# Two transformer blocks with routed experts: the down panels of the routed stages issued by ScalarE

### What is the reference?

```
# first routed stage: 16 experts, width 512
for e in range(N_EXPERTS):
    h = jax.nn.silu(t @ w1[e]) * (t @ w3[e])
    out = out + combine[:, e:e + 1] * (h @ w2[e])
...
# second routed stage: 8 experts, width 3584
for e in range(N_EXPERTS_2):
    y = y + dense_gate[..., e:e + 1].astype(h.dtype) * swiglu(h, w_gate[e], w_up[e], w_down[e])
# swiglu: (silu(h @ w_gate) * (h @ w_up)) @ w_down
```

### Which lines change?

In the two routed stages, in the main pass, SyncE leaves out the down panels from the fifth panel of a stage on. ScalarE issues each of them itself, after its copy of the third chunk of the panel that follows the one whose slot is refilled, and waits for the same count of rests as SyncE did before. Its load goes through ScalarE's queue and raises the same semaphore of the slot. Gate and up panels stay with SyncE.

```diff
+    def by_scalar(f, lane, g, side):
+        return f["routed"] and lane is f["main"] and side == "D" and g >= len(f["slots"])
...
         def unit_loads(f, n, lane, u):
...
                     wait = (lane.chunk_lo, lane.c0 + 4 * (g - held + 1))
+                if by_scalar(f, lane, g, side):
+                    continue
                 load(slot_of(f, g), KT * f["pairs"][p], source(f, n, u, side, p), wait, lane.full)
...
+        def load_down(f, lane, u, q):
+            g = nth_panel(f, u, q[1], q[2]) + len(f["slots"]) - 1
+            order = panel_order(f)
+            if q[3] != 2 or lane is not f["main"] or g >= len(order) * f["n"]:
+                return
+            side, p = order[g % len(order)]
+            if not by_scalar(f, lane, g, side):
+                return
+            act.wait_ge(chunk_lo, f["c0"] + 4 * (g - len(f["slots"]) + 1))
+            act.dma_start(slot(slot_of(f, g), 1, KT * f["pairs"][p])[:, 0, :],
+                          down_source[0](f, feeds.index(f), g // len(order), side, p)).then_inc(slot_full[slot_of(f, g)], 16)
...
                     if u or lane is not f["main"] or count[q] >= f["early"]:
                         split_chunk(f, lane, q, u)
+                    if f["routed"]:
+                        load_down(f, lane, u, q)
```

More of the change, by code:

```diff
@@ L1101, in mod_cols @@
         return tile[:, at:at + 1]
+    down_source = []
     block = ctx.enter_context(nc.Block())
@@ L1132, in source @@
             return cols(gate_w if side == "G" else up_w, c0, width)
+        down_source.append(source)
         def unit_loads(f, n, lane, u):
```

### What did one profiled run look like?

How to read it: one execution, slowest core, us unless ns; L and a number is a source line. 1 busy time by engine, 2 the same in 40 slices (tenths; PEclk the granted TensorE clock), 3 DMA queues, 4 the chain that set the end, 5 groups by cost and what they waited for, 6 DMA issues and landing times.

```text
span 2074.3 us, 27372 instructions
## 1 busy us (share of the span) xinstructions
PE 2039.3 (98%) x10870; PEld 1742.1 (84%) x10870; DVE 1773.6 (86%) x2190; ACT 1437.8 (69%) x1741; POOL 57.4 (3%) x81
## 2 busy tenths in 40 slices
PE   9999999999999999999999999999999999999997
PEld 8889999988888877888898888888888888888886
DVE  4786877779999877778779999999999999999998
ACT  4567455557888656444647888888888888788884
POOL 0000000000000000000000000000000000000000
PEclk9999999999999999999999999999999999999999
DMA  8754786579999844687627999999999999999993
GB/s 347 309 225 165 300 321 249 203 294 400 381 383 373 342 158 165 261 336 268 268 77 310 390 371 393 359 395 378 377 388 371 388 358 398 380 377 383 381 412 127
DMA packets 57690, 661.84 MB, mean 319 GB/s; under 512 B 6608, under 2 KB 7632, under 8 KB 16208
## 3 DMA queue, kind: packets, MB, share of 16 engines
q1 hardware_dynamic: 44656, 593.64, 73.1%
q0 software_dynamic: 10672, 59.26, 7.6%
q10 hardware_dynamic: 2224, 7.08, 0.9%
HBM read 648.41 MB, written 11.54 MB: 318 GB/s over the span
## 4 chain that ended last, share of the span: by engine, by line
PE 87%; DVE 7%; DMA 3%; ACT 2%; issue 1%; SPq 0%; DVEq 0%; ACTq 0%; POOLq 0%
PE psum L2906 60%; PE psum L2620 15%; PE psum L2597 3%; DVE stage_lo L2251 3%; PE psum L3109 2%; PE psum L2576 1%; PE psum L2532 1%; DMA arena<-back 1%; DMA mixer_tiles<-c_in 1%; DMA back<-y_tok,to_row 1%; DVE ring_split L1919 1%; DMA ring<-w_in_in 0%; DVE ring L1778 0%; PE psum L2966 0%; PE psum L2871 0%
## 5 line engine op out<-in xcount | busy, mean ns | idle before, releaser
L2251 DVE TENSOR_TENSOR stage_lo<-ring,stage_hi 128x1024 fp32r<-128x1024 f32 (+1 forms) x718 | 851.8, 1215 | 52.3 <-ACT stage_hi L1629 35.0
L1629 ACT ACTIVATE stage_hi<-ring 128x1024 fp32r<-128x1024 f32 (+1 forms) x718 | 743.5, 1055 | 187.8 <-PE psum L2906 184.2
L2906 PE MATMUL psum<-stage_hi,x_hi 128*128 128x512 f32 (+1 forms) x1344 | 528.7, 393 | 1.7 <-DVE stage_lo L2251 1.7
L2906 PE MATMUL psum<-stage_hi,x_lo 128*128 128x512 f32 (+1 forms) x1344 | 521.1, 388 | 0.0
L2906 PE MATMUL psum<-stage_lo,x_hi 128*128 128x512 f32 (+1 forms) x1344 | 519.9, 387 | 0.0
L2906 PEld LDWEIGHTS psum<-stage_hi,x_lo 128*128 128x128 f32 x1344 | 252.3, 188 | 53.1
L2906 PEld LDWEIGHTS psum<-stage_hi,x_hi 128*128 128x128 f32 x1344 | 252.5, 188 | 52.3 <-DVE stage_lo L2251 2.6
L2906 PEld LDWEIGHTS psum<-stage_lo,x_hi 128*128 128x128 f32 x1344 | 252.8, 188 | 49.1
L2251 DVE TENSOR_TENSOR stage_lo<-mixer_tiles,stage_hi 128x1024 fp32r<-128x1024 f32 x216 | 258.1, 1221 | 13.9 <-ACT stage_hi L1629 9.1
L2620 PE MATMUL psum<-mixer_split 128*128 128x256 f32 x1288 | 261.7, 284 | 2.3 <-DVE mixer_split L1953 1.8
L2906 PE MATMUL psum<-stage_hi,h_hi 128*128 128x512 f32 x656 | 258.1, 393 | 1.5 <-DVE h_lo L2465 1.5
(11 more groups left out here) (326 smaller groups left out, 2086.7 us busy)
## 6 DMA issues: line engine op xcount, KB each, us to landing
ring<-moe_w_gate_in SPq DMA_DIRECT2D x42, 2048.0 KB, 9.7
ring<-moe_w_up_in SPq DMA_DIRECT2D x42, 2048.0 KB, 9.7
ring<-moe_w_down_in SPq DMA_DIRECT2D x42, 2048.0 KB, 9.8
ring<-w_in SPq DMA_DIRECT2D x36, 2048.0 KB, 10.8
ring<-w_in_in SPq DMA_DIRECT2D x15, 2048.0 KB, 9.6
mixer_tiles<-moe_w_up_in SPq DMA_DIRECT2D x14, 2048.0 KB, 10.1
mixer_tiles<-moe_w_down_in SPq DMA_DIRECT2D x14, 2048.0 KB, 9.8
mixer_tiles<-moe_w_gate_in SPq DMA_DIRECT2D x14, 2048.0 KB, 10.0
```

The lines of the kernel that those rows point to most:

```text
L1629: act.activation(chunk_view(stage_hi, f, side, p, c), chunk_source(f, u, side, p, c), ACT.Copy)\
L2251: dve.tensor_tensor(chunk_view(stage_lo, f, side, p, c), chunk_source(f, u, side, p, c), chunk_view(stage_hi, f, side, p, c).bitcast(F32), ...
L2906: ins = pe.matmul(dst, a, b, start=start, stop=stop)
```

### What were the times without the change?

| | before |
|---|---|
| time, median of 3 runs | 2074.75 us (2072.71 to 2075.85) |
| the profiled execution: its time | 2076.07 us |
| its span | 2074.3 us |
| TensorE busy | 2039.3 us (98%) |
| VectorE busy | 1773.6 us (86%) |
| ScalarE busy | 1437.8 us (69%) |
| granted clock, mean | 0.997 |
| chain of waits, share on TensorE | 87% |
| hardware queue q1 (SyncE's loads) | 593.64 MB |
| hardware queue q10 | 7.08 MB |

### Did it help?

The kernel needs nearly the same time, 0.15% more.

| | before | after |
|---|---|---|
| time, median of 18 runs each | 2074.88 us | 2078.47 us (2076.45 to 2080.5) |
| ratio | | 1.0015, 95% interval 1.0009 to 1.0021 |
| span of the profiled execution | 2074.3 us | 2078.5 us |
| TensorE busy | 2039.3 us | 2042.3 us |
| queue q10 (ScalarE's) | 7.08 MB | 158.08 MB |

The change made the kernel slower by 3.6 us, with an interval of 1.9 to 4.4 us (0.0009 and 0.0021 of 2075).

A forecast was written before the change was run, and what follows sets the result against it. TensorE was taken to set the pace in the routed stages, with nothing removed from it and nothing added. With +0.5 us for the stages' ends the forecast was 2075.3 us, range 2072.5 to 2080.5.

The forecast's parts named there:

- within 0.2%: Whole kernel: the time stays within 0.2% of the kernel before; chance 0.76.
- The mechanism of the steady part: Middle of the routed stages, 1300 to 1500 us: TensorE busy for all 200.00 us, later down loads covered by slack.
- TensorE sets the pace, nothing is to be gained.: Routed stages: TensorE busy 200.00 of 200 us, so only moving a load can't shorten them; nothing removed, nothing added.
- An issue costs ScalarE 0.33 us, and the wait for the rests is over.: 72 down issues on ScalarE, 24 us in all, fit its idle time; VectorE's rests should already be done.
- The panel is asked for 3.3 us later, 2.8 us of slack are left.: Mid-stage down panel: first copy 12.6 us after the new issue, landing 9.8 us, so 2.8 us left.
- the 1 to 3 us that were set aside: Down panel's slack: the next gate load, now beside it in another queue, may take 1 to 3 us.
- ScalarE's lead over TensorE: Routed stages: ScalarE runs some stages ahead of TensorE, which covers a first lateness of that size.
- +0.5 us for the stages' ends.: Ends of the routed stages: the only time added in the forecast sum, 0.5 us.
- The strongest way to the other side: each down panel lands past its copy, 0.5 us per panel, 2111 us.: Shared DMA engines make 72 down panels late, TensorE loses 36 us; slower by over 0.2% had chance 0.17.

### Why was the prediction right, and which term it mis-sized?

The prediction was 2075.3 us in a range of 2072.5 to 2080.5, and "within 0.2%" as the likeliest case; measured were 2078.47 us and a ratio of 1.0015 (1.0009 to 1.0021). The mechanism of the steady part was right. The loss came at a place that the prediction did not look at, and the range held it because it reached 5.2 us above the forecast, not because this place was foreseen; the interval's upper end even lies just past 0.2%.

**The main cause of the measured slowdown.** In the last unit of the first routed stage a 1 MB load (`arena<-back`, the rows that the other units wrote) runs on GpSimd's queue while weights stream in. With a down load beside it in ScalarE's queue, it lands in 19.1 us instead of 16.8. VectorE waits for it 5.2 us instead of 2.9. Meanwhile it makes no rests (the panel less its rounded copy, which TensorE's products read), and the stage ends 2.4 us later. With only the one down load that runs beside the rows given back to SyncE, the stage ended 1.9 us sooner again. With the same late issue moments in SyncE's own queue the kernel took 2075.84 us beside 2075.92 of the kernel before; with the issues one chunk sooner in ScalarE's queue it took 2080.03 beside the same 2075.92. And with VectorE's addition of the rows moved four chunks later, so that it waits for nothing, the kernels with and without the change reached the end of that stage within 0.04 us of each other (474.68 and 474.72 us from the same point in the first block).

**"TensorE sets the pace, nothing is to be gained."** Right. From 1300 to 1500 us it is busy for 200.00 us in both kernels, and the second routed stage up to its last unit takes 1205.29 us before and 1205.37 after.

**"An issue costs ScalarE 0.33 us, and the wait for the rests is over."** Right in the steady part: an issue takes 0.34 us there and the third copy starts after its usual 0.29 us of waiting for TensorE. Elsewhere ScalarE does wait at its issues: 1.3 us in all near the start of the first routed stage and 1.5 near that of the second, and, where VectorE stands, 3.1 us at its next down issue. The last cost nothing more, as VectorE's work behind its addition kept the same pace in both kernels (10.95 us from the addition to the same later instruction).

**"The panel is asked for 3.3 us later, 2.8 us of slack are left."** The size was off, the outcome right. The issue goes out with the start of the third copy and not behind it, so the delay is 2.2 us (15.9 less 13.7 us from issue to first use). The landing grew from 9.8 to 11.0 us, at the lower end of the 1 to 3 us that were set aside (in the four other kernels where ScalarE issues these loads it was 10.1 to 10.8), and 2.7 us are left in the middle. Three of the 56 loads still came late, by 0.6 to 1.0 us, and ScalarE's lead over TensorE covered that, as the prediction said.

**"+0.5 us for the stages' ends."** This is the term that failed: it measured 2.4 us, all of it at the end of the first routed stage. The prediction looked at the panels' own deadlines in the steady part and took the ends as a round number. It didn't ask which other loads are in flight there, and who waits for them. The wait of VectorE for the rows (2.9 us) stood in the trace of before. It had already used up TensorE's lead: with a wait of 2.0 us (the kernel with the change in the second stage alone) TensorE was busy for 100.00 of the 100 us from 600 on, with 2.9 us for 99.76. From there a longer wait came through at full length: 2.3 us more wait, 2.4 us later at the stage's end.

**"The strongest way to the other side: each down panel lands past its copy, 0.5 us per panel, 2111 us."** It didn't happen: three of 56 were late in the second routed stage, and TensorE lost nothing there.

**What stays open.** The traces account for 2.4 us, the medians differ by 3.6, and 2.4 lies inside the interval of 1.9 to 4.4. Whether the other 1.2 us are chance isn't settled: three kernels with loads by ScalarE whose traces lose about 0.5 us or nothing by the end of the first routed stage have ratios of 1.0003 to 1.0005, each with an interval that holds 1. The profile after also loses 2.0 us before that stage, up to 384 products of the first block at 250.98 us before and 253.01 after. In that stretch the change does nothing yet, and the granted clock was 0.88 from 66 to 80 us where the kernel before had 1.00. This point lies between 250.98 and 253.56 us in the eight traces: at 251.85 in a kernel whose down loads are all ScalarE's, and at 253.50 in one whose loads are all SyncE's, in an execution of 2078.42 us of a kernel with a median of 2075.84. So the 2.0 us aren't put down to the change. But both kernels built from the kernel before have it by 251.80 and five of the six built from the changed one at 253.01 or later, so a small effect of the program's layout isn't ruled out.

Why a load in ScalarE's queue makes the row load land later isn't shown either. The Trainium skill, "DMA: Bandwidth & Descriptors", section "Queues, rings and completion order", says that each DMA engine goes round-robin between the queue rows it has work for, a packet at a time. The landing times would fit a smaller share for the row load: 16.3 to 17.5 us in five kernels with one weight queue beside it, 18.6 to 19.4 in three with two. But the traffic of the kernel after doesn't show a smaller share: 9.5 us after its issue the row load had moved 0.95 MB, against 0.53 MB in the kernel before, and it was its last 0.1 MB that came late. So no run here shows that this rule is the cause.

### What carries over to other kernels?

Moving loads to a second issuing queue brought hardly more bandwidth here (377 GB/s before and 381 after in the middle of the second routed stage), and the one that lost was a load in a third queue (16.8 to 19.1 us). Before moving loads to another queue, list the waits for loads of all other queues, and look first at those that already end an engine's lead; here one wait of 2.9 us out of a span of 2074 was all of the loss that the traces can place. A wait can be made harmless by moving the instruction that waits to a later place in its engine's program. VectorE's addition four chunks later did that for the change (ratio 1.0003 instead of 1.0015), though on the kernel before it moved the time by nothing that the runs can show (ratio 1.0000).

### What did the runs show of the hardware?

In the kernel after, the slowing of the row load (q0, GpSimd's queue; q1 is SyncE's and q10 ScalarE's) is a matter of its last packets. DMA queues from 677 to 683 us (packets, MB, share of 16 engines):

```profile
q10 hardware_dynamic: 67, 1.10, 42.9%
q0 software_dynamic: 242, 0.95, 38.5%
q1 hardware_dynamic: 49, 0.54, 21.2%
```

and from 688 to 692.6 us, where the load lands:

```profile
q1 hardware_dynamic: 136, 1.97, 100.3%
q0 software_dynamic: 8, 0.02, 1.3%
```

and in the kernel before from the row load's issue at 671.4 to 680.9 us:

```profile
q0 software_dynamic: 129, 0.53, 13.5%
```

By 683 us, 9.5 us after its issue, the row load had moved 0.95 MB, more than the 0.53 MB of the kernel before at the same distance, and still it took 2.3 us longer: the last 0.1 MB took over 9 us. The last 0.02 MB had 1.3% of the engines' time, less than one of sixteen engines, and in this stretch ScalarE's queue moved next to nothing. The kernel in which ScalarE issues one chunk sooner had another course. Its queues from 672 to 681.9 us:

```profile
q0 software_dynamic: 123, 0.50, 12.4%
```

There the row load moved as much as in the kernel before by this distance, and it still landed only after 19.4 us. In both kernels the early rate of the load says nothing of when it lands. Which engine lagged, and why, isn't shown here.

The row loads of the second routed stage lengthened too, and no wait of a computing engine for them shows in the traces of before and after. Time to landing of the two (us min/median/max), before:

```profile
L1295 POOL DMA_DIRECT2D arena<-back x2: 747/754/761, 1952.2 to 1953.0; - x2
...
DMA to landing us min/median/max: 16.2/22.0/27.9
```

and after:

```profile
L1305 POOL DMA_DIRECT2D arena<-back x2: 747/754/761, 1957.7 to 1958.5; - x2
...
DMA to landing us min/median/max: 18.8/26.4/34.1
```

The longer of the two took 27.2 to 28.4 us in the three kernels where SyncE issues all weights of that stage and 31.8 to 35.4 us in the five where ScalarE issues the down panels.
